# Moving cache copies to other stages and another queue, and part of one group's K and V into the first phase, in a decoder layer

**Profile.** One profiled execution on the slowest core, in us unless ns is written; L12 is line 12 of the kernel. 1 busy time (PEld: TensorE's weight loads), 2 busy tenths in 40 slices (PEclk: granted clock), 3 DMA queues, 4 the chain that ended last, 5 costly groups with the idle time before them and its releaser, 6 DMA issues.

```text
span 1356.3 us, 22345 instructions; the slowest of 8 cores (1334.1 to 1356.3 us)
## 1 busy us (share of the span) xinstructions
PE 1130.9 (83%) x7192; PEld 569.9 (42%) x7192; DVE 716.7 (53%) x1257; ACT 448.1 (33%) x908; POOL 265.4 (20%) x236
## 2 busy tenths in 40 slices
PE   2767999987777886999998879999999999990293
PEld 1355546454243442444453434444444444440141
DVE  1511674754555663544449875372644537460297
ACT  0122434443333332333335673304132240420142
POOL 3433331410224233000003341000000000020044
PEclk9888999987788987999999999999999999995697
DMA  9987124898986849877698516699999999999622
GB/s 184 167 163 169 47 81 114 162 177 176 161 155 131 154 85 165 159 135 130 117 188 221 183 54 124 102 166 165 167 165 165 165 164 165 164 164 164 163 93 109
DMA packets 57699, 199.48 MB, mean 147 GB/s; under 512 B 6162, under 2 KB 18578, under 8 KB 51316
## 3 DMA queue, kind: packets, MB, share of 16 engines
q1 hardware_dynamic: 40820, 127.24, 41.9%
q0 software_dynamic: 16768, 70.82, 34.4%
HBM read 249.12 MB, written 106.89 MB: 262 GB/s over the span
## 4 chain that ended last, share of the span: by engine, by line
PE 61%; DMA 13%; SPq 7%; DVE 7%; issue 4%; ACT 4%; POOL 3%; DVEq 0%; ACTq 0%; POOLq 0%
PE ps L593 18%; PE ps L871 15%; PE ps L857 13%; SPq L1598 7%; PE ps L627 3%; PE ps L837 3%; DMA y<-arena 2%; DMA arena<-xmt 2%; PE ps L744 2%; PE ps L651 2%; DMA k2048p<-arena 2%; DMA arena<-wao 1%; DMA osc<-arena 1%; DMA arena<-kv 1%; ACT arena L959 1%
## 5 line engine op out<-in xcount | busy, mean ns | idle before, releaser
L593 PE MATMUL ps<-arena 128*128 128x512 bf16 (+2 forms) x1760 | 354.0, 357 | 52.8 <-DMA arena<-xmt 33.8
L871 PE MATMUL ps<-arena 128*128 128x512 bf16 x1088 | 242.6, 383 | 64.7 <-ACT arena L1087 59.8
L593 PEld LDWEIGHTS ps<-arena 128*128 128x128 bf16 x1760 | 156.1, 101 | 238.4 <-issue 104.6
L857 PE MATMUL ps<-arena 128*128 128x512 bf16 (+1 forms) x1280 | 242.8, 349 | 1.2 <-ACT arena L1077 0.9
L871 PEld LDWEIGHTS ps<-arena 128*128 128x128 bf16 x1088 | 106.7, 99 | 194.1 <-issue 71.0
L1398 DVE TENSOR_TENSOR arena<-ps,arena 128x512 f32<-128x512 f32 x238 | 161.0, 690 | 37.2 <-DVE arena L1398 29.3
L1386 DVE TENSOR_TENSOR arena<-arena 128x512 bf16<-128x512 f32 (+1 forms) x80 | 52.1, 652 | 218.0 <-ACT arena L1087 218.0
L857 PEld LDWEIGHTS ps<-arena 128*128 128x128 bf16 x1280 | 115.3, 98 | 123.7 <-issue 5.0
L1087 ACT ACTIVATE arena<-ps 128x512 f32<-128x512 f32 (+1 forms) x160 | 82.3, 530 | 250.9 <-PE ps L857 250.5
L959 ACT ACTIVATE arena<-ps,arena 128x256 bf16<-128x256 f32 x192 | 75.5, 477 | 119.8 <-DVE arena L1202 86.5
L1301 DVE TENSOR_TENSOR arena<-ps,arena 128x512 f32<-128x512 f32 x64 | 41.3, 687 | 101.5 <-PE ps L744 86.5
(11 more groups left out here) (134 smaller groups left out, 1082.7 us busy)
## 6 DMA issues: line engine op xcount, KB each, us to landing
kv2048s<-c SPq DMA_DIRECT2D x64, 1020.0 KB, 49.8
arena<-kv POOLq DMA_DIRECT2D x24, 1024.0 KB, 13.6
kv512s<-c SPq DMA_DIRECT2D x16, 1008.0 KB, 16.9
arena<-xm SPq DMA_DIRECT2D x17, 512.0 KB, 6.1
y<-arena SPq DMA_DIRECT2D x17, 512.0 KB, 2.6
arena<-wup POOLq DMA_DIRECT2D x8, 1024.0 KB, 19.6
arena<-wdn POOLq DMA_DIRECT2D x8, 1024.0 KB, 19.9
osc<-arena SPq DMA_DIRECT2D x16, 264.0 KB, 6.2
```

The costliest lines, as they stand in the source:

```text
L593: m = pe.matmul(ps[B.bank(key)][:, 0:n], w[:, kc, :], xsrc[:, kc, tok], start=(kc == 0), stop=(kc == KC - 1))
L857: m = pe.matmul(ps[B.bank(x)][:, 0:n], wup_t[G % 2][:, kc, fi * 128:(fi + 1) * 128], x1B[bi][:, kc, :], start=(kc == 0), stop=(kc == KC - 1))
L871: m = pe.matmul(ps[B.bank(key)][:, :], hid[G % 2][bi][:, fi, tt % 4 * 128:tt % 4 * 128 + 128], wdn_t[G % 2][:, fi, hf * 512:(hf + 1) * 512 ...
```

**Old kernel.**

| | before |
|---|---|
| time, median of 3 runs | 1354.3 us (1351.24 to 1356.81) |
| profiled execution, time | 1357.36 us |
| its span, slowest of 8 cores | 1356.3 us (1334.1 to 1356.3) |
| TensorE matmul busy | 1130.9 us, 83% |
| VectorE busy | 716.7 us, 53% |
| ScalarE busy | 448.1 us, 33% |
| GpSimd busy | 265.4 us, 20% |
| moved by the core's DMA engines | 199.48 MB, mean 147 GB/s |

**Computes.**

```python
z = jnp.einsum('btd,dn->btn', x, w_in)
yc, conv_state = short_conv(gb, gc, hc, conv_prev, conv_w)
for gi, (window, dil) in enumerate(((128, 1), (512, 4), (2048, 16))):
    q, k = rope(z[q cols], pos), rope(z[k cols], pos)
    v = z[v cols]
    o, lse = dilated_attn_prompt(q, k, v, dil)        # prompt tokens
    o, lse, kv = dilated_attn_sample(q, k, v, kv_prev[gi], dil, window)
    # new_kv = concatenate([kv_prev, k/v])[:, -window:]
ya = sum of the groups' o, weighted by exp(lse)
gates = jax.nn.sigmoid(z[..., -2 * D_MODEL:] + b_gate)
mixed = gates[..., :D_MODEL] * (yc @ w_conv_out) + gates[..., D_MODEL:] * (ya @ w_attn_out)
x1 = layer_norm(ALPHA * x + mixed @ w_o, ln1_g, ln1_b)
hid = jnp.square(jax.nn.relu(x1 @ w_up))
x2 = layer_norm(ALPHA * x1 + hid @ w_down, ln2_g, ln2_b)
```

**Modification.** Group 1 (dilation 4) has its K of all five blocks and its first eight V tiles put into the first phase, between the `kp` and `vp` of group 2; for that its buffers no longer share their place with the first inputs. The cosine and sine tables are laid out block by block and loaded with one DMA and one semaphore for each block. The cache copies get other places: the first 43 of the list are issued by ScalarE on its own queue, one behind the relu of 3 in 7 up tiles of feed-forward groups 1 to 5; the other 53 stay with SyncE, and the feed-forward stage has none of these at fixed places. The memset of `Qbd`, its fill and some waits of the convolution move back a little.

```diff
-        L += [("v", 2, idx) for idx in range(5)]
+        early = [("qk", 1, bi, 1) for bi in range(NB)] + [("v", 1, idx) for idx in range(8)]
+        L += [("v", 2, idx) for idx in range(3)]
         for b in range(4):
             L += [("kp", 2, b)]
             for r in range(4):
-                L += [("vp", 2, 4 * b + r)] + ([("v", 2, 5 + 3 * b + r)] if r < 3 else [])
+                idx = 3 + 4 * b + r
+                L += [("vp", 2, 4 * b + r)] + ([("v", 2, idx)] if idx < 17 else [])
+                if r % 2:
+                    L.append(early.pop(0))
+            if b == 3:
+                L += early
...
-            fill += [("qk", g, bi, 1) for bi in range(NB)] + [("qk", g, bi, 0) for bi in range(NB)]
...
+            if g == 1:
+                fill += [("qk", g, bi, 0) for bi in range(NB)] + [("v", g, idx) for idx in range(8, 17)]
...
         for i in range(4):
-            fill += ([("ct", i - 1)] if i > 0 else []) + [("c0", i)] + [("c", i, bi) for bi in range(NB)]
+            fill += [("c0", i), ("c", i, 0)] + ([("ct", i - 1)] if i > 0 else []) + [("c", i, bi) for bi in range(1, NB)]
...
+        NAC = len([1 for x, k in UPN.items() if 0 < x[1] < 6 and k * 3 % 7 < 3])
+        ACOPIES = list(COPIES[:NAC])
...
                     act.activation(r[:, 0:n], ps[B.bank(x)][:, 0:n], AF.Relu).then_inc(S["rl"], 1)
+                    if x[1] > 0 and x[1] < 6 and k * 3 % 7 < 3:
+                        o, i = ACOPIES.pop(0)
+                        act.dma_start(out=o, in_=i).then_inc(S["d_cpy"], 16)
...
-                cs, sn = tabm[:, 0, t0:t0 + n], tabm[:, 1, t0:t0 + n]
-                dve.wait_ge(S["d_tabm"], 32)
+                cs, sn = tabm[:, 2 * t0:2 * t0 + n], tabm[:, 2 * t0 + n:2 * t0 + 2 * n]
+                dve.wait_ge(S["d_tb%d" % x[2]], 16)
...
-            left = list(COPIES)
+            left = list(COPIES[NAC:])
...
-            sp.dma_start(out=tabm[:, 0, :], in_=cosm).then_inc(S["d_tabm"], 16)
-            sp.dma_start(out=tabm[:, 1, :], in_=sinm).then_inc(S["d_tabm"], 16)
-            sp_tab(0)
+            sp_tb(0)
...
+                if x[0] == "qk" and x[1] == 2 and x[3] == 0 and x[2] < 4:
+                    sp.wait_ge(S["d_xm%d" % x[2]], 16)
+                    sp_tb(x[2] + 1)
+                    if x[2] == 3:
+                        sp_tab(0)
...
-                if x[0] == "S" and 1 <= x[1] < 16 or x[0] == "PT" and (x[1] < 16 and x[1] % 4 or x[1] >= 16 and x[1] % 2):
+                if x[0] == "S" and 1 <= x[1] < 16 or x[0] == "PT" and (x[1] < 7 or x[1] >= 16 and x[1] % 2) or x[0] == "PV" and (x[1] < 7 or x[1] in (18, 22)):
                     copy_at(B.end(x + ((1, 3) if x[0] == "S" else (1,))))
+                if x in (("vp", 2, 13), ("vp", 2, 15)):
+                    copy_at(B.end(x))
...
                 sp_xf(k)
-                if k % 2 == 0:
+                if True:
                     copy_at(B.end(("wo", k - 3, 0)))
...
-            for x in FM:
-                if x[0] == "u" and x[1] > 0:
-                    if x[1] < 6 and UPN[x] * 4 % 7 < 4:
-                        copy_at(B.end(x) - 1)
             while left:
                 copy_at(B.end(("u", 7, 0, 0)))
...
+        def sp_tb(bi):
+            t0, n = BLOCKS[bi]
+            sp.dma_start(out=tabm[:, 2 * t0:2 * (t0 + n)], in_=tabm_d[:, 2 * t0:2 * (t0 + n)]).then_inc(S["d_tb%d" % bi], 16)
```

More of the change, by code:

```diff
@@ L152, in build_program @@
     caches = [din("c128", [NSEQ, 128, 512]), din("c512", [NSEQ, 512, 512]), din("c2048", [NSEQ, 2048, 512])]
-    cosm = din("cosm", [128, T])
-    sinm = din("sinm", [128, T])
+    tabm_d = din("tabm", [128, 2 * T])
     tabp_d = din("tabp", [5, 128, 1024])
@@ L208, in build_program @@
         OS = [Sf[:, 528 * i:528 * i + 528].rearrange("p (j c) -> p j c", j=2) for i in range(3)]
-        Pb = ar.alloc(BF16, 2, 4, 256)
-        PTt = ar.alloc(BF16, 2, 8, 128)
+        PPt = ar.alloc(BF16, 4096)
+        Pb = PPt[:, 0:2048].rearrange("p (j h k) -> p j h k", j=2, h=4)
+        PTt = PPt[:, 2048:4096].rearrange("p (j a k) -> p j a k", j=2, a=8)
         kT, qT, Vx = [None] * 3, [None] * 3, [None] * 3
@@ L220, in build_program @@
         alloc_group(1)
-        tabm = ar.alloc(F32, 2, T)
+        tabm = ar.alloc(F32, 2 * T)
         wr = [ar.alloc(BF16, 2048) for _ in range(5)]
@@ L225, in build_program @@
         vst = [ar.alloc(F32, 256) for _ in range(3)]
[L226 to L232, removed]
         xq = ar.alloc(BF16, KC, 512)
-        tpr.append(ar.alloc(F32, 2, 512))
+        tpr = [None, ar.alloc(F32, 2, 512)]
+        tpr[0] = ar.alloc(F32, 2, 512)
+        xpr = [ar.alloc(BF16, KC, 512), PPt.rearrange("p (k n) -> p k n", k=KC)]
+        ar.free(xpr[0], tpr[0])
         ar.free(kT[2], qT[2], Vx[2])
@@ L260, in build_program @@
         wg_t = [ar.alloc(BF16, 2, KC, 128)]
-        ar.free(kT[0], qT[0], Vx[0], Pb, PTt)
+        ar.free(kT[0], qT[0], Vx[0], PPt)
         Wc = ar.alloc(BF16, 4, D)
@@ L328, in build_program @@
                 fill += [("vp", 1, r) for r in range(4)]
-            fill += [("qk", g, bi, 1) for bi in range(NB)] + [("qk", g, bi, 0) for bi in range(NB)]
-            if g == 0:
-                fill += [("vp", 0, 0)]
-            fill += [("v", g, idx) for idx in range(17)]
+            if g == 1:
+                fill += [("qk", g, bi, 0) for bi in range(NB)] + [("v", g, idx) for idx in range(8, 17)]
+            else:
+                fill += [("qk", g, bi, 1) for bi in range(NB)] + [("qk", g, bi, 0) for bi in range(NB)]
+                fill += [("vp", 0, 0)] + [("v", g, idx) for idx in range(17)]
             L += spread(groups, fill, lambda x: COST[x[0]])
@@ L341, in build_program @@
             groups += [[("PT", u - 1), ("S", u), ("RB", v)], [], [("PV", u - 1)] + ([("MG", v - 1)] if v >= 1 else []), [("YT", v - 2)] if v >= 2 else []]
-        groups += [[("PT", 23)], [("PV", 23), ("MG", 7), ("YT", 6)], [], []]
+        groups += [[("PT", 23)], [("PV", 23), ("MG", 7), ("YT", 6)], [], [], []]
         fill = []
         for i in range(4):
-            fill += ([("ct", i - 1)] if i > 0 else []) + [("c0", i)] + [("c", i, bi) for bi in range(NB)]
+            fill += [("c0", i), ("c", i, 0)] + ([("ct", i - 1)] if i > 0 else []) + [("c", i, bi) for bi in range(1, NB)]
         P4AT = len(L)
@@ L902, in act_program @@
                         projections_over(act)
-                        act_qbd()
                     act_c0(x[1])
@@ L906, in act_program @@
                     act_c(*x[1:])
+                    if x[1:] == (0, 1):
+                        act_qbd()
                 elif x[0] == "ct":
@@ L919, in act_vp @@
                 act.wait_ge(S["mm"], B.end(("PV", 7, 1)))
-            elif g == 1 and r == 0:
-                act.wait_ge(S["mm"], B.end(("vp", 2, 15)))
             act.wait_ge(S["mm"], B.end(("vp", g, r)))
@@ L1103, in dve_program @@
             dve.memset(epsb, LN_EPS).then_inc(S["cinit"], 1)
-            dve.memset(Vx[2][:, :, :, 64:66], 1.0).then_inc(S["cinit"], 1)
+            for g in (2, 1):
+                dve.memset(Vx[g][:, :, :, 64:66], 1.0).then_inc(S["cinit"], 1)
             for x in L:
@@ L1107, in dve_program @@
                     dve_rope(x)
[L1108 to L1112, removed]
                 elif x[0] == "one":
@@ L1124, in dve_program @@
                         projections_over(dve)
-                        dve.memset(Qbd, 0.0).then_inc(S["qb0"], 1)
                     dve_c0(x[1])
@@ L1128, in dve_program @@
                     dve_c(*x[1:])
+                    if x[1:] == (0, 0):
+                        dve.memset(Qbd, 0.0).then_inc(S["qb0"], 1)
                 elif x[0] == "g":
@@ L1244, in dve_c0 @@
             if i > 0:
-                dve.wait_ge(S["mm"], B.end(("cT", i - 1)))
                 dve.wait_ge(S["c0"], NB * i)
@@ L1266, in dve_c @@
             else:
+                if i > 0 and bi == 1:
+                    dve.wait_ge(S["mm"], B.end(("cT", i - 1)))
                 m = dve.tensor_tensor(ux[bi % 2][:, 2:2 + n], ps[B.bank(kC)][:, 0:n], hsb[hk % 2][:, 0:n], ALU.mult)
@@ L1452, in pool_program @@
                     pool_w(7)
-                elif x == ("v", 1, 0):
-                    pool.wait_ge(S["mm"], B.end(("qk", 1, 4, 1, 1)))
+                elif x == ("vp", 1, 3):
+                    pool.wait_ge(S["mm"], B.end(("kp", 1, 0, 1)))
                     pool_w(8)
@@ L1567, in pool_rope @@
                     pool.wait_ge(S["mm"], B.end(("S", 7, 1, 3)))
-                elif g == 1:
-                    pool.wait_ge(S["mm"], B.end(("vp", 2, 15)))
             else:
@@ L1816, in _prep_inputs @@
         pos_p = np.concatenate([by16, np.arange(PF - 512, PF)]) * half
-        m["cosm"], m["sinm"] = _rope_tables(pos_m)
+        cosm, sinm = _rope_tables(pos_m)
+        m["tabm"] = np.ascontiguousarray(np.concatenate([a[:, t0:t0 + n] for t0, n in BLOCKS for a in (cosm, sinm)], axis=1))
         cosp, sinp = _rope_tables(pos_p)
```

**Forecast.** The prediction took the kernel to be bound, before the last feed-forward groups, by a backlog of cache copies on SyncE's queue holding back the stores of y. Its sum was 1354 - 57 + 20 - 10 + 5 = 1312 us, range 1285 to 1338.

**Outcome.** The kernel now needs 1.5% more time.

The changed kernel takes 1374.9 us (median of 4 runs, 1374.3 to 1377.6), the kernel before 1355.6 us beside it: a ratio of 1.015, 95% interval 1.012 to 1.018. It is slower by about 20 us.

The account below looks back on a forecast made before the run.

Parts of the forecast that it names:

- the stall of TensorE ahead of the last down projections: Near the end of the feed-forward stage: y no longer queues behind cache copies, so a stall of about 57 us goes; -57 us.
- the 23 large copies around the first attention units: First attention units: three large copies in a unit, 145 us of DMA, make the units bound by DMA; +20 us.
- 75 us of DMA slack: Around the first attention units: slack of 53 + 22 = 75 us, from DMA shares of 0.19 and 0.71.
- the strongest way to end slower: Early attention units last as long as their three copies, +55 us; output projection's input tiles held 20 us more; 1366 us.
- K and V in the first phase: First phase: five K blocks and eight V tiles, about 25 us of matmul time, fill TensorE's idle time; -10 us.
- seven more copies in the output projection: Output projection: seven more cache copies issued there were to cost +5 us.

**Why the prediction was wrong.**

The forecast was 1312 us, 42 us faster; the kernel took 1374.9 us, about 20 us slower. The main cause is the 23 copies of 1020 KB put around the first attention units: they cost 66 us there where 20 were forecast, more than the 61 us that the change won at the end.

**Forecast: the stall of TensorE ahead of the last down projections goes, -57 us. Right.** Before, 54 large copies stood on SyncE's queue until 1242 us and held back the first stores of y; TensorE worked 2.7 us in the 60 us from 1217 us, and works 59.7 there now. The feed-forward stage with the end went from 538 to 477 us, -61. With 43 large copies still in this stage, but on ScalarE's queue, it took 501 us: about 37 us came with y no longer standing behind copies (and 11 large copies fewer), and some 24 with halving them.

**Forecast: the 23 large copies around the first attention units cost 20 us. This step failed, and it is the main cause of the slower kernel.** The stage from the first to the eighth attention store went from 75 to 141 us, +66. With these copies left out altogether, and their rows of the cache not written, it took 64.5 us and the kernel 1303.8 us, 0.954 of the kernel before, where the changed kernel has 1.015. With the same number of copies there but 16 of them of 240 KB and 7 of 1008 KB, and the large ones in the feed-forward stage, it took 88 us and the kernel 1352.6 us, 0.990.

The prediction had the load right (23 copies at 6.3 us, 145 us) and set it against 75 us of DMA slack. By its own figures 145 - 75 = 70 us of copying had no room, close to the 66 us measured; the 20 us it wrote down follow from none of them. The slack, too, was read over 140 us, of which these units take 75. The stores of the results wait behind the copies on the same queue (31.7 us to landing in place of 2.7) and have three buffers, so nothing may lag by more than about three units. Twenty large copies are issued within these units: 20 x 6.3 = 126 us, and with some 10 us of other transfers (a share of 0.16 over 64 us without the copies) this is close to the 141 us that they took. In short, with stores and copies on one queue a unit lasts as long as its copies. The prediction had named this case as the strongest way to end slower, with 1366 us, and had given a slower kernel a chance of 0.06.

The queue alone isn't the whole cause. With the attention stores on ScalarE's queue and the copies unchanged, these units took 86.5 us, but units 8 to 15 took 18 us and the stretch to the output projection 21.5 us longer. The feed-forward stage took 10 us longer, as ScalarE was held in issuing its own copies, and the slowest core fell further behind the others; the kernel stayed at 1.017. The bytes have to be moved beside something. The list gave SyncE's places the large copies and began the feed-forward stage with 16 small ones, so the DMA share there fell to 0.41 and 0.36 from 900 to 1060 us while TensorE was busy without a gap. Room was left unused there and used where it did not exist. That it could have been used is shown from 900 to 1000 us: with large copies on ScalarE's queue TensorE was busy 100 of 100 us at a DMA share of 0.97. The stage as a whole then took 21 us more, as later issues held ScalarE.

**Forecast: K and V in the first phase save 10 us. The mechanism was right, but it gives nothing here.** The prediction's reading of the page was off: TensorE is 2, 7, 6 and 7 tenths busy in the first four slices, not two to four tenths. It had room all the same, as the first phase took 160 us with the work there and without it. Without the 23 copies the units take 64.5 us, 10 less than before, and TensorE has 13 us less work in them (56 us in place of 69). With the copies, the units last 141 us whether K and V are moved ahead or not: TensorE's work isn't what they wait for.

**Forecast: seven more copies in the output projection cost 5 us. Mis-sized.** There were five more, 12 in place of 7, as SyncE's list runs out there, and they cost 17.5 us (121 to 138.5). The 17 input tiles stand behind them on SyncE's queue and have three buffers, and their landing went from a median of 6.1 us to 18.8. With every second copy taken out the stage took 122 us again, and the kernel 1.0066 in place of 1.0137 of the kernel before.

In sum, 1354 - 57 + 20 - 10 + 5 = 1312 was forecast; with the stages as measured it is -61 + 66 + 17.5 + 2.5 (first phase) - 10 (units 8 to 15 and the stretch behind them) = +15 of the 20 us. The last two terms belong to no step of the prediction and were not tested; the remaining 5 us lie between medians of cores by stage and the time of the slowest core.

**What to carry to other kernels.**

Transfers without a deadline are sized by bytes, not by number: add up the bytes of each stage against its DMA share, and put the largest where that share is low and TensorE is busy. A store or load with few buffers shouldn't stand behind them on its queue; where it does, the stage can last as long as the transfers ahead (141 us here in place of 75), and another queue mostly moves the debt on when the DMA engines are full anyway. When a list is split between two places, look at which sizes each part gets. And take the cost of a load from its own subtraction, load less room, before writing a smaller number.

**What the runs showed of the hardware.**

- Another queue gives a store a share but not the way: with the copies on SyncE's queue and the stores on ScalarE's, landing fell from 31.7 to 16.9 us, against 2.1 us without the copies. The Trainium skill, "DMA: Bandwidth & Descriptors", section "Queues, rings and completion order", has each DMA engine go round between the queues that have work; the trace is in line with this, as the store then lands neither behind all copies nor as if alone, but it doesn't show the turns themselves.
- An issue can hold the engine that issues. A copy took ScalarE 0.58 us while its queue had room, and 3 to 15 us once several large copies were under way; in the kernel with 43 large copies there this added up to 16 to 48 us on each core.
- While the units waited for DMA, the granted clock of TensorE fell too: 0.64 of the full 2.4 GHz on average from 205 to 280 us, where it was busy 36 of 75 us, against 0.98 when it was busy 71. Averages below 1 mean that part of the time ran at 1.2 GHz.
